# A unit's scales moved into the step of its scans, in the first layer's recurrence

### Which function is being tuned?

```python
f = lb_d + (1.0 - lb_d) * jax.nn.sigmoid(z)      # first layer: lb_d = 0
k = (1.0 - lb_d) * jax.nn.sigmoid(-z);  g = jnp.log(f)
b = jnp.cumsum(g, axis=3)                        # within a chunk
q_in = q * jnp.exp(b);  k_in = k * jnp.exp(-b)
scores = tril(jnp.einsum('bhncd,bhnsd->bhncs', q_in, k_in))
o_intra = jnp.einsum('bhncs,bhnsv->bhncv', scores, v)
d_state = jnp.einsum('bhncd,bhncv->bhndv', k * jnp.exp(b_last - b), v)
S = dec_n[..., None] * S + ds_n;  o_n = jnp.einsum('bhcd,bhdv->bhcv', q_n, S)
```

### Which lines change?

Only the first layer's step order changes, on two engines. ScalarE: the two scales of unit s are computed in step s (they were those of unit s-1), behind the inflow and the norm; and the copy of keys stands between the gate's exponential and its log. VectorE: the second-half scan comes between key and query, the first-half scan right behind the query; all carries, and the decays, come behind both scans.

```diff
 # act_hg, layer 0
-                    if now:
-                        scales(s - 1, 0)
-                        scales(s - 1, 1)
                     if 2 <= s <= NU + 1:
                         inflow(s - 2)
                     if end:
                         rstds(s - 4, 0)
+                    if end:
                         rstds(s - 4, 1)
+                    if here:
+                        scales(s, 0)
+                    if here:
+                        scales(s, 1)
                     if second(s - 3):
                         squares(s - 3)
                     if new:
                         gate(s + 1, 0)
-                        gate(s + 1, 1)
                     if now:
                         keys(s - 1)
+                    if new:
+                        gate(s + 1, 1)
                     continue
 # dve_hg, layer 0 (layer 1 keeps its order)
                 if now:
                     key(s - 1)
+                elif new:
+                    scan(s, 1)
                 if now:
                     query(s - 1)
-                    decays(s - 1)
-                if old and layer == 0:
-                    carry(s - 2, 0)
-                if new:
-                    scan(s, 1)
-                if old:
-                    carry(s - 2, 1)
-                if new:
-                    scan(s, 0)
...
+                else:
+                    if new:
+                        scan(s, 0)
+                    if old:
+                        carry(s - 2, 0)
+                    if now:
+                        decays(s - 1)
+                    if old:
+                        carry(s - 2, 1)
                 if old:
                     carry(s - 2, 2)
                     carry(s - 2, 3)
```

More of the change, by code:

```diff
@@ L963, in act_hg @@
             for s in range(NU + 4):
-                now, new, end = 1 <= s <= NU, s + 1 < NU, second(s - 4)
+                now, here, new, end = 1 <= s <= NU, s < NU, s + 1 < NU, second(s - 4)
                 if layer == 0:
-                    if now:
-                        scales(s - 1, 0)
-                        scales(s - 1, 1)
                     if 2 <= s <= NU + 1:
@@ L1307, in dve_hg @@
                     mask(s - 2)
-                if old and layer > 0:
-                    inflow(s - 2)
+                    if layer > 0:
+                        inflow(s - 2)
                 if now:
                     key(s - 1)
-                if old and layer > 0:
-                    carry(s - 2, 0)
+                if layer > 0:
+                    if old:
+                        carry(s - 2, 0)
+                elif new:
+                    scan(s, 1)
                 if now:
                     query(s - 1)
-                    decays(s - 1)
-                if old and layer == 0:
-                    carry(s - 2, 0)
-                if new:
-                    scan(s, 1)
-                if old:
-                    carry(s - 2, 1)
-                if new:
-                    scan(s, 0)
+                if layer > 0:
+                    if now:
+                        decays(s - 1)
+                    if new:
+                        scan(s, 1)
+                    if old:
+                        carry(s - 2, 1)
+                    if new:
+                        scan(s, 0)
+                else:
+                    if new:
+                        scan(s, 0)
+                    if old:
+                        carry(s - 2, 0)
+                    if now:
+                        decays(s - 1)
+                    if old:
+                        carry(s - 2, 1)
                 if old:
```

### Where does the old version spend its time?

How to read it: one execution, slowest core, us unless ns; L and a number is a source line. 1 busy time by engine, 2 the same in 40 slices (tenths; PEclk the granted TensorE clock), 3 DMA queues, 4 the chain that set the end, 5 groups by cost and what they waited for, 6 DMA issues and landing times.

```text
span 2072.0 us, 29980 instructions; the slowest of 8 cores (2049.1 to 2072.0 us)
## 1 busy us (share of the span) xinstructions
PE 1869.9 (90%) x9932; PEld 905.5 (44%) x9932; DVE 856.5 (41%) x1554; ACT 800.2 (39%) x1548; POOL 224.3 (11%) x244
## 2 busy tenths in 40 slices
PE   6799888688999999999999887868999999999996
PEld 4344444344444444444444444434444444444443
DVE  4313888466541111311131388866545111122213
ACT  5236888366321101211132777845633110023202
POOL 0000223100011101110000012320001110011100
PEclk9899999799999999999999988869999999999998
DMA  7633001302066665666553300121205657466762
GB/s 202 139 81 41 2 1 22 112 1 42 7 76 82 80 83 71 102 78 80 77 122 63 41 1 2 22 75 37 42 1 72 82 72 94 57 95 103 109 84 82
DMA packets 183525, 136.38 MB, mean 66 GB/s; under 512 B 4432, under 2 KB 168528, under 8 KB 183376
## 3 DMA queue, kind: packets, MB, share of 16 engines
q0 software_dynamic: 165952, 89.14, 33.8%
q1 hardware_dynamic: 17424, 45.32, 7.0%
HBM read 198.29 MB, written 16.78 MB: 104 GB/s over the span
## 4 chain that ended last, share of the span: by engine, by line
PE 74%; DVE 6%; issue 6%; DMA 6%; ACT 6%; SPq 1%; POOL 1%; DVEq 0%; ACTq 0%; POOLq 0%
PE ps L314 40%; PE ps L689 15%; PE ps L638 5%; PE ps L429 3%; DMA WB<-w_in 2%; PE ps L494 2%; DVE BIG L1291 2%; PE ps L393 1%; PE ps L495 1%; PE ps L479 1%; ACT BIG L920 1%; DMA WB<-w_gate_up 1%; PE ps L328 1%; SPq L1507 1%; PE ps L706 1%
## 5 line engine op out<-in xcount | busy, mean ns | idle before, releaser
L314 PE MATMUL ps<-hT,WB 128*128 128x512 bf16 x4480 | 1017.5, 388 | 44.9 <-DMA WB<-w_in 27.9
L314 PEld LDWEIGHTS ps<-hT,WB 128*128 128x128 bf16 x4480 | 440.8, 100 | 583.3 <-issue 94.1
L1009 ACT ACTIVATE BIG<-ps 128x512 f32<-128x512 f32 x176 | 104.6, 598 | 620.8 <-PE ps L314 620.7
L1356 DVE TENSOR_TENSOR BIG<-BIG,ps 128x512 bf16<-128x512 f32 x176 | 121.0, 688 | 457.8 <-PE ps L314 453.7
L689 PE MATMUL ps<-BIG,WB 128*128 128x512 bf16 x1408 | 304.5, 379 | 4.4 <-DVE BIG L1356 3.3
L689 PEld LDWEIGHTS ps<-BIG,WB 128*128 128x128 bf16 x1408 | 137.5, 98 | 171.5 <-issue 6.3
L1401 POOL DMA_DIRECT2D WB<-w_gate_up x88 | 76.9, 878 | 711.9 <-PE ps L314 453.9
L1372 DVE TENSOR_TENSOR xT<-xT,ps 128x512 f32<-128x512 f32 x64 | 44.0, 688 | 264.9 <-PE ps L689 264.9
L638 PE MATMUL ps<-BIG,WB 128*128 128x512 bf16 x512 | 115.2, 387 | 5.2 <-DVE BIG L1171 5.2
L726 ACT ACTIVATE BIG<-xT 128x512 bf16<-128x512 f32 x128 | 74.8, 625 | 113.7 <-DVE xT L1372 69.8
L1184 DVE SCALAR_TENSOR_TENSOR ps<-ps,BIG 128x512 f32<-128x512 f32 (+7 forms) x212 | 95.0, 485 | 17.5 <-PE ps L479 12.2
(11 more groups left out here) (120 smaller groups left out, 1693.1 us busy)
## 6 DMA issues: line engine op xcount, KB each, us to landing
WB<-w_gate_up POOLq DMA_DIRECT2D x88, 512.0 KB, 8.7
WB<-w_down POOLq DMA_DIRECT2D x16, 1408.0 KB, 11.8
WB<-w_in POOLq DMA_DIRECT2D x18, 512.0 KB, 7.6
BIG<-BIG SPq DMA_DIRECT2D x64, 129.8 KB, 2.5
BIG<-x SPq DMA_DIRECT2D x16, 512.0 KB, 5.8
spill<-xT SPq DMA_DIRECT2D x8, 1024.0 KB, 12.7
xT<-spill SPq DMA_DIRECT2D x8, 1024.0 KB, 13.9
out<-BIG SPq DMA_DIRECT2D x16, 512.0 KB, 2.9
```

The costliest lines, as they stand in the source:

```text
L314: last = e.matmul(bank[0:n, :], wap[:, kc, c0:c0 + n], hT[:, kc, blkslice(blk)], start=kc == 0, stop=kc == KC - 1)
L1009: e.activation(out=SIL[gi % 2], in_=PS[(gi % 2) * 2][:], func=AF.Silu).then_inc(*tick("act_ffn", ("fsil", layer, gi)))
L1356: e.tensor_tensor(out=actT[:, j, b2 * 512:(b2 + 1) * 512], in0=SIL[gi % 2], in1=PS[(gi % 2) * 2 + 1][:], op=ALU.mult).then_inc(*tick("dve_ ...
```

### How long did it take before?

| what | value |
|---|---|
| time, median of 3 runs | 2078.93 us (2078.59 to 2177.07) |
| the profiled execution's own time | 2073.57 us |
| its span (slowest core, core 5) | 2072.0 us |
| spans of the 8 cores | 2049.1 to 2072.0 us |
| TensorE busy over the span | 90% |
| 220 to 240 us (first layer's recurrence) | PE 16.45, DVE 17.78, ACT 16.98 of 20.00 us |
| 240 to 260 us (the same) | PE 15.77, DVE 17.48, ACT 18.72 of 20.00 us |
| query product (L1236), mean | 0.68 us |
| exponential of the gate (L889), mean | 0.60 us |

### What was predicted before the run?

ScalarE and VectorE, not TensorE, were taken to set the first layer's steps. +10 us without outputs and 0 to +2 us with outputs shift the later stages by their sum: 2088 us, 8 times in 10 between 2073 and 2098.

### Faster or slower?

About level: a run takes 0.4% more time than it did.

The kernel with the change takes 2087.18 us (median of 9 runs), the kernel before 2079.32 us (median of 9 runs on the same chip). The ratio is 1.004, with a 95% interval of 1.0024 to 1.0056: slower by about 8 us. (The ratios are of fast runs alone: in some executions of every kernel the cores of one die show a lower granted clock and take longer.) The forecast was 2088 us, between 2073 and 2098. The profiled execution took 2085.95 us, its span is 2084.4 us (core 2).

A forecast was written before the change was run, and what follows sets the result against it.

The forecast's parts named there:

- this ring: First layer's recurrence, one step: scan, query, scan, scales, exponential, copy of keys, log, then next scan; claimed 5.00 us.
- hand-overs and overlaps: Within that 5.00 us sum: the two hand-overs between engines were taken to cancel against overlaps within the engines.
- +10 us over some 16: First layer's steps without outputs: each goes from 4.36 to about 5.0 us, over some 16 of them +10 us.
- 0 to +2 us: First layer's steps with outputs: ring about 5.6 us, within the present 5.70; inflow may cost 0.1 us a step.
- ScalarE's own work is the limit: First layer's steps with outputs: scales follow without a wait, so ScalarE's work sets the 5.70 us step.

### Why the prediction held, and where its parts did not

The forecast was 2088 us and the kernel took 2087.18 us, a ratio of 1.004 (1.0024 to 1.0056). The cause that was named is real: with the scales of a unit computed in the step of its scans and ahead of the next unit's log, scan, query, scan, scales, exponential, copy of keys and log follow one another, and the next scan waits for that log. A step without outputs can't be shorter than this ring, 4.87 us. Moving the scales behind the log, and nothing else, took the kernel from 1.004 to 0.9993 (0.9969 to 1.0017) of the time before; making the ring 0.67 us longer by a second copy of keys made the shortest step 0.68 us longer. But the measured 8 us are a balance of this ring and of two effects as large as it, which the prediction did not see.

Point by point (a step is measured from one unit's second scan to the next unit's):

- **The size of the ring.** The prediction added durations to 5.00 us and let hand-overs and overlaps cancel; the shortest step is 4.87 us. In the timeline of the kernel after, a scan's result reaches ScalarE 0.2 us after its end, and independent operations of ScalarE start about 0.1 us before the one ahead has ended (0.58 us long, 0.47 us apart). The Trainium skill, "ScalarE: Activation LUTs", section "What ACT_TABLE_LOAD costs", gives about 93 ns for this overlap of back-to-back operations; the trace agrees (0.11 us).
- **Steps without outputs, "+10 us over some 16".** Nine steps that lie wholly without outputs went from 40.5 to 46.5 us, or +0.67 us each, where 5.0 - 4.36 = 0.64 was forecast. The size came out right partly by luck, since not all of it is the ring's. With the scales behind the log, so with the ring open, the nine still take 43.9 us: 0.29 us a step is the ring's, and most of the rest comes with VectorE's order. The mean with the change, 46.5 / 9 = 5.17 us, lies above the ring's 4.87 us because 25 of 72 such steps, on eight cores, wait for TensorE as well. With the head and the steps of transition, 22 of a core's 31 steps, the growth is 14.0 us (106.0 to 120.0, mean of the cores): the mechanism held and the term was somewhat too small.
- **Steps with outputs, "0 to +2 us" since "ScalarE's own work is the limit".** This is the step of the prediction that failed. Nine steps with outputs did not grow; they went from 57.0 to 53.5 us. Before, 44 of 72 such steps on eight cores took 5.58 to 5.81 us, and in those that the prediction had looked at ScalarE was indeed never idle. The other 28 took 7.11 to 7.49 us: a ring through TensorE (copy of keys, inflow, projection of the next gate, outputs, squares, exponential, log, copy) in which the projection had taken 2.89 to 3.58 us in place of 1.89 us. On core 2 the squares waited 13.3 us for the outputs in sum, which the prediction had not looked at. The change takes the log out of this ring. Done alone, the move of the copy ahead of the log made the kernel faster, ratio 0.9938 (0.9921 to 0.9956), and took the nine to 49.7 us; the long ones were all gone, and so were the slow projections ahead of them. With the whole change 8 steps over 6.5 us are left, and 61 take 5.74 to 5.90 us, as all 72 do with the ring open: there VectorE's order, not the ring, goes with the small growth.
- **VectorE's order.** The prediction gave it no price of its own. Alone it costs 1.0029 (1.0003 to 1.0054): the carries, each waiting for the one before, no longer have a scan between them, and the shortest step goes from 4.31 to 4.51 us.

Put in a row, one edit at a time: the copy ahead of the log, 0.9938; VectorE's order added to it (this is the whole change with the scales moved behind the log), 0.9993; the scales ahead of the log added, 1.004. (Each ratio is to the kernel before on the same chip.) The loss of 0.4% is thus a gain of about 0.6%, a loss of about 0.55% from VectorE's order and one of about 0.47% from the ring. The prediction's sum came out right in part by luck: its two unseen terms, the gain from the copy and the cost of VectorE's order, nearly cancel.

Not settled: why VectorE's order costs 0.55% on top of the moved copy and 0.29% without it (the two intervals of such differences overlap). Part of it may be TensorE's clock, since with the order added to the moved copy the projections of this stage that took over 2.3 us rose from 35 of 244 to 70 of 242; this was not tested apart.

### What carries over to other kernels?

In a software pipeline over several engines, a step can be no shorter than the longest ring of waits that closes within it, nor than the work of its busiest engine; pulling an operation one step ahead shortens the wait that one sees, and can tie the next step's start to this step's end. Before moving an operation, write down the ring that it will lie in, with start-to-start times, and follow every "waits for" of the engines on it: an engine's idle time is free only for work outside the ring. And a change of several moves should be tried move by move, since one of three here was worth 0.6% by itself and the other two hid it.

### What did the runs show of the hardware?

The busy time by engine and the granted clock (PEclk) in three stretches of 5 us with outputs, core 2, of the kernel before and then of the kernel with the copy of keys moved alone. The columns are the stretch, its length, the busy us and instructions of PE, PEld, DVE, ACT and POOL, then PEclk, the DMA share and GB/s:

```profile
276.00:281.00 5.00, 4.20 (x34) 2.50 (x32) 3.60 (x9) 2.81 (x7) 2.17 (x2) 0.87 0.01 3
281.00:286.00 5.00, 4.47 (x39) 2.95 (x40) 3.61 (x10) 4.75 (x12) 0.26 (x1) 1.00 0.00 0
286.00:291.00 5.00, 4.04 (x18) 1.93 (x18) 4.32 (x10) 4.36 (x11) 1.73 (x2) 0.66 0.00 0
```

```profile
276.00:281.00 5.00, 4.06 (x41) 2.92 (x41) 4.75 (x11) 4.91 (x12) 1.64 (x2) 1.00 0.00 0
281.00:286.00 5.00, 4.69 (x42) 3.05 (x42) 4.90 (x10) 4.91 (x12) 1.64 (x3) 1.00 0.01 3
286.00:291.00 5.00, 4.44 (x40) 2.83 (x40) 4.81 (x10) 4.88 (x12) 1.69 (x2) 1.00 0.00 0
```

In the kernel before, TensorE's granted clock changes between its two levels, 1.2 and 2.4 GHz, within this stage (means of 0.87 and 0.66 of full speed in two of these stretches). Ahead of its inflow matmuls TensorE waits about 1.1 us in these steps, in the stretch at 1.00 too. A projection of eight matmuls at the slow level takes 3.21 us in place of 1.89 us, and, where TensorE lies in the ring, the whole step about 7.4 us in place of 5.7. With the copy moved, these waits are 0.94 us or less, and all three stretches run at 1.00. The Trainium skill, "TensorE: Matmul & The Clock Gate", section "What's actually happening", says that the slow level is the default and recent activity releases it; the rows agree in direction only. Whether the shorter waits are what kept the clock up was not tested apart from the move.

The slow level did not leave the kernel, it moved. Of the projections that start in the nine steps with outputs (72 on eight cores), 31 took over 2.3 us before and none with the copy moved alone; of those in the nine steps without outputs (64), none did before and 17 do with the copy moved. There the steps have room for them: all but three of the 72 take 4.30 to 4.84 us (4.31 to 4.60 us before). What a slow stretch of TensorE's clock costs depends on whether TensorE lies in the ring of that step.
